# Chain of states: half of a step's outputs alternates with the next step's states, and one direction's sums move to ScalarE and GpSimd

## The chip, the cores and the metric

The kernel runs on one core of a Trainium2 chip. The metric is the device time of one execution in microseconds (us), the median of three runs. The core's engines are TensorE (PE; PEld is its weight load), VectorE (DVE), ScalarE (ACT), GpSimd (POOL) and SyncE (SP, which issues DMAs; ScalarE issues some too).

## What is computed

One layer of an encoder on two sequences, 512 and 2048 tokens of width 1024, in float32. Per token it has a recurrent mixer (RWKV-7, eight heads of 64, forwards and backwards), differential attention (four heads), a projection and a gate. The part that matters here is the scan of the recurrent mixer:

```python
def step(state, inp):
    r_t, w_t, k_t, v_t, a_t, b_t = inp
    sa = jnp.einsum('dbhij,dbhj->dbhi', state, a_t)
    state = (state * w_t[..., None, :] + sa[..., :, None] * b_t[..., None, :]
             + v_t[..., :, None] * k_t[..., None, :])
    y_t = jnp.einsum('dbhij,dbhj->dbhi', state, r_t)
    return state, y_t
...
_, ys = lax.scan(step, state0, xs)
y = jnp.moveaxis(ys[:, 0] + ys[::-1, 1], 0, 1)
```

The states of the two directions (d) are independent; their outputs are added at the end.

## The kernel before

The kernel works in phases with a barrier of all engines between them: `conv_phase` and `rest_phase` (projections), `unit_phase`, `chain_phase`, two `attention_phase`s (512, then 2048 tokens) and `output_phase`. Both sequences lie one after the other in 20 chunks of 128 tokens, 4 and 16. `unit_phase` has brought each chunk into the form "new state = M x old state + own part, output = R x old state + local part", for four pairs of heads (g) and two directions. M, R and the own part of pair 0 lie in DRAM (`carry`, 128 KB a chunk and direction), those of pairs 1 to 3 on chip (`kept`); the local parts of the outputs lie in DRAM (`local`, 256 KB a chunk).

`chain_phase` runs the 20 steps. In step t direction 0 works on chunk t and direction 1 on the chunk that mirrors it in its sequence. A sequence's first half of steps finds both chunks untouched: their local parts are loaded to `ysum` (`local_in`) and the outputs added. In the second half (`last`) each chunk gets its second direction, and is then stored to `y`.

The work around the change, per step before:

- TensorE waits for the step's carry (`carry0` to `carry3`, a ring of four buffers `cb`) and for the state (`h_evac`). It issues 16 products of 64x64 by 64x64 (line 1656, to the bank `hb`) for the new states: d, g and half of the partitions h, on the tiles of the array where rows and columns are both half h. Then it issues 16 products of 64x64 by 64x128 (line 1662, to the banks `yb`, one for each direction, two of each in turn), on the tiles where rows are half h and columns the other. Each product is two instructions in the trace, called passes here.
- VectorE adds the own part to the new states in three instructions (lines 1634 and 1636; `h_evac`), then waits for the outputs (`y_ready`) and adds both directions' banks to `ysum` (line 1645; `y_evac`). At a sequence's start it clears the state (line 1631).
- SP loads the carry of step t when step t-4's sums are both done (line 1594, `y_evac`), and behind the last of them `ident` and the first parts of the attention's operands (`following.load`, lines 1690 to 1694: `at_qz`, `at_kT`, `at_v`).
- ScalarE only issues DMAs: the local parts of step t+3 once step t's states are done (line 1610, `h_ready`), and the stores of `y` after the sums of a `last` step (line 1620). GpSimd only makes the position table of the next phase (`following.places`).

The state buffers `H`, the carry ring and the attention's first table `at_wide` are set up ahead. The phase ends when every queue is through, and the barrier lets the attention begin (line 2097 for TensorE, line 1910 for SP's load of `at_lv`).

Of the kernel before, what the change touches and what calls it, by code (L numbers as in the profile page):

```python
# [5 lines left out]
ALU = mybir.AluOpType  # L6
# [12 lines left out]
P = 128  # L19
# [1542 lines left out]
def chain_phase(nc, units, tokens, sequences, carry, local, kept, y, following, ident, ident_d):  # L1562


    G = RW_WIDTH // P
    NCH = tokens // P
    with Phase(nc, "ch") as ph:
        cb = [units.carry_in] + [units.room[:, 512 * i:512 * i + 512].rearrange("p (d n) -> p d n", d=2) for i in range(3)]
        H = [units.room[:, 1536 + 512 * i:2048 + 512 * i].rearrange("p (u c) -> p u c", c=64) for i in range(2)]
        ysum = ph.sb("ysum", [P, NCH, G * P])  # L1570
        hb = ph.banks("hb", 2)
        yb = ph.banks("yb", 4)
        s = {n: ph.sem(n) for n in ("carry1", "carry2", "carry3", "h_ready", "h_evac", "y_ready", "y_evac", "first_stored", "ident")}
        s["carry0"] = units.carried
        ph.sems.append(units.carried)
        loaded = [ph.sem(f"local{c}") for c in range(NCH)]
        block = ph.ctx.enter_context(nc.Block())
        carry_v = carry.rearrange("c p d n -> c d p n")
        local_v = local.rearrange("(g c) p k n -> c k p g n", g=G)
        steps = [(i, first, t, (t, 2 * first + count - 1 - t), t - first >= count // 2)  # L1580
                 for i, (first, count) in enumerate(sequences) for t in range(first, first + count)]

        def carry_at(t, chunk, rows, d, g, a, b):
            if g == 0:
                return cb[t % 4][rows, d, a:b]
            return kept[rows, (g - 1) * NCH + chunk[d], d, a:b]

        @block.sync
        def _(sp):
            for i, first, t, chunk, last in steps:  # L1590
                if t >= 4:
                    sp.wait_ge(s["y_evac"], 2 * t - 6)
                for d in range(2 if t else 0):
                    sp.dma_start(cb[t % 4][:, d, :], carry_v[chunk[d]][d]).then_inc(s[f"carry{t % 4}"], 16)
            sp.dma_start(ident[:, :], ident_d).then_inc(s["ident"], 16)
            for part in range(4):
                following.load(sp, part)
            sp.wait_ge(s["ident"], 16)

        @block.gpsimd  # L1600
        def _(pool):
            following.places()

        @block.scalar
        def _(act):
            def local_in(step):
                i, first, t, chunk, last = step
                if not last:
                    for c in chunk:
                        act.dma_start(ysum[:, c, :].rearrange("p (g t) -> p g t", t=P), local_v[c][0]).then_inc(loaded[c], 16)  # L1610
            for step in steps[0:3]:
                local_in(step)
            for i, first, t, chunk, last in steps:
                if t + 3 < NCH:
                    act.wait_ge(s["h_ready"], t + 1)
                    local_in(steps[t + 3])
                if last:
                    act.wait_ge(s["y_evac"], 2 * t + 2)
                    for c in chunk:
                        act.dma_start(y[c], ysum[:, c, :]).then_inc(following.s["y_stored"] if i else s["first_stored"], 16)  # L1620
            act.wait_ge(s["first_stored"], 16 * sequences[0][1])

        @block.vector
        def _(dve):
            for part in range(8):
                following.distances(dve, part)
            for i, first, t, chunk, last in steps:
# [12 lines left out]
                if last:  # L1640
                    dve.wait_ge(s["y_evac"], 2 * t)
                for d in range(2):
                    c = chunk[d]
                    dve.wait_ge(loaded[c], 16)
                    nc.vector.tensor_tensor(ysum[:, c, :], yb[2 * (t % 2) + d][:, :], ysum[:, c, :], ALU.add).then_inc(s["y_evac"], 1)

        @block.tensor
        def _(pe):
            for i, first, t, chunk, last in steps:
                pe.wait_ge(s[f"carry{t % 4}"], 32 * (t // 4) + 32)  # L1650
                pe.wait_ge(s["h_evac"], t + i + 1)
                old = H[t % 2]
                units = [(d, g, h) for d in range(2) for g in range(G) for h in range(2)]
                for d, g, h in units:
                    hs, u = slice(64 * h, 64 * h + 64), G * d + g
                    ins = nc.tensor.matmul(hb[t % 2][hs, 64 * u:64 * u + 64], carry_at(t, chunk, hs, d, g, P, P + 64), old[hs, u, :], start=True, stop=True)
                ins.then_inc(s["h_ready"], 1)
                if t >= 2:
                    pe.wait_ge(s["y_evac"], 2 * t - 2)
                for d, g, h in units:  # L1660
                    hs, ys = slice(64 * h, 64 * h + 64), slice(64 - 64 * h, 128 - 64 * h)
                    ins = nc.tensor.matmul(yb[2 * (t % 2) + d][ys, P * g:P * g + P], old[hs, G * d + g, :], carry_at(t, chunk, hs, d, g, 0, P), start=True, stop=True)
                ins.then_inc(s["y_ready"], 1)


class Ahead:
# [1052 lines left out]
```

## Time and profile before

| | us |
|---|---|
| three timed runs | 3201.18, 3198.53, 3199.79 |
| their median | 3199.79 |
| the profiled execution | 3202.11 |
| its span, first to last instruction | 3200.4 |
| TensorE matmul busy | 3072.2 (96%) |
| VectorE busy | 2323.3 (73%) |
| ScalarE busy | 1469.0 (46%) |
| GpSimd busy | 829.3 (26%) |
| `chain_phase`, first state product to last store issued | 1894.3 to 1951.9 |
| mean granted TensorE clock | 0.984 of full speed |

The profile is one execution. Busy shares are over the whole span and say little of a stage that is 58 us long, so the rows below are of that stage. A timeline row gives the start in us, the duration in us, engine, line, operation, tiles and the number of instructions merged in it, and in brackets the engine's idle time before it with what ended it. Matmul durations include the way through the array, so rows overlap.

### The profile page before, as it was taken

Reading aid. Unit: us, or ns where it says so; the run is one execution under the profiler, and the core shown is the slowest. Engines: PE = TensorE matmul, PEld = TensorE weight load, DVE = VectorE, ACT = ScalarE, POOL = GpSimd, SP = SyncE. Lnnn points to the kernel's source line nnn. Section 1 sums busy time; section 2 is a strip of 40 time slices with the busy share of each in tenths; the row PEclk is TensorE's granted clock in tenths of the full one; section 3 lists DMA queues with packets and bytes.
Section 4 is the critical chain, followed back from the end, with each engine's and each line's share of the span. In section 5 each row is a group of like instructions: output and inputs, shape, how many; then the busy total and the mean of one; then the engine's idle time right before and its main releaser. Section 6 shows DMA issues by size and latency. Waiting matters only on the chain. (4 is left out here: it accounts for less than half of the span.)

```text
span 3200.4 us, 67961 instructions
## 1 busy us (share of the span) xinstructions
PE 3072.2 (96%) x26625; PEld 2072.3 (65%) x26625; DVE 2323.3 (73%) x4206; ACT 1469.0 (46%) x3409; POOL 829.3 (26%) x1147
## 2 busy tenths in 40 slices
PE   8999999999999999799999989899999989999998
PEld 6887887544444444588888876677777744444444
DVE  4676666589999998277676768788888968854444
ACT  4555554444344444344444424577777722213322
POOL 0333243400000000133333311344444422222211
PEclk9999999999999999899999998899999999999999
DMA  4444443821433422555545557200000165531211
GB/s 170 156 134 137 161 145 126 286 91 59 125 90 110 128 67 87 159 176 172 145 144 143 146 151 243 73 19 15 22 15 18 64 222 177 177 111 60 82 66 43
DMA packets 312299, 377.48 MB, mean 118 GB/s; under 512 B 121756, under 2 KB 233832, under 8 KB 309552
## 3 DMA queue, kind: packets, MB, share of 16 engines
q1 hardware_dynamic: 296832, 361.64, 35.4%
q10 hardware_dynamic: 15152, 11.50, 1.1%
q8 instruction: 214, 3.51, 0.5%
q14 instruction: 101, 0.83, 0.1%
HBM read 205.31 MB, written 167.77 MB: 117 GB/s over the span
## 5 line engine op out<-in xcount | busy, mean ns | idle before, releaser
L2097 PE MATMUL at_g<-at_kT,at_qz 64*128 64x512 f32 x1088 | 286.8, 614 | 14.0 <-PEq L44 8.7
L2123 PE MATMUL at_pb<-at_v,at_attT 64*128 64x128 f32 x4352 | 285.7, 279 | 5.4 <-ACT at_o L1981 3.2
L658 PE MATMUL cv_pj<-u_room,w 128*128 128x257 f32 x1248 | 280.2, 384 | 2.0 <-DVEq L491 1.1
L2123 PEld LDWEIGHTS at_pb<-at_v,at_attT 64*128 64x128 f32 x4352 | 264.2, 190 | 7.4 <-issue 7.2
L658 PEld LDWEIGHTS cv_pj<-u_room,w 128*128 128x128 f32 x1248 | 237.2, 191 | 46.6 <-issue 12.0
L1080 PE MATMUL rs_tm<-w,rs_uT 128*128 128x512 f32 x480 | 207.7, 592 | 0.0
L1973 ACT COPY at_attT<-at_tb 128x512 f32<-128x512 f32 (+1 forms) x288 | 146.7, 561 | 111.2 <-PE at_tb L2109 111.1
L1020 DVE TENSOR_TENSOR rs_tmp<-rs_tt,u_room 128x63 f32<-128x63 f32 (+20 forms) x189 | 169.7, 898 | 26.9 <-POOL rs_tt L907 21.2
L1080 PE MATMUL rs_tm<-w,x_pair 128*128 128x512 f32 x416 | 183.1, 600 | 6.3 <-PEq L44 6.3
L658 PE MATMUL cv_pj<-cv_uT,w 128*128 128x257 f32 x832 | 183.5, 379 | 0.0
L1022 DVE TENSOR_TENSOR rs_tt<-rs_tt,rs_tmp 128x63 f32<-128x63 f32 (+20 forms) x189 | 173.3, 917 | 6.5
L658 PEld LDWEIGHTS cv_pj<-cv_uT,w 128*128 128x128 f32 x832 | 156.3, 189 | 26.9 <-issue 4.6
L2097 PEld LDWEIGHTS at_g<-at_kT,at_qz 64*128 64x128 f32 x1088 | 121.6, 193 | 77.5 <-issue 49.4
L1080 PEld LDWEIGHTS rs_tm<-w,rs_uT 128*128 128x128 f32 x480 | 90.4, 190 | 110.0 <-issue 110.0
L176 POOL TENSOR_TENSOR pack_room<-cv_ak,cv_up 128x512 f32<-128x512 f32 x38 | 52.3, 1377 | 397.6 <-ACT full L390 397.6
L2334 ACT COPY fn_ops<-fn_tr 128x512 f32<-128x512 f32 x60 | 35.0, 583 | 248.9 <-PE fn_tr L2544 246.8
L1965 ACT ACTIVATE at_sca<-at_sca,at_nm 128x2048 f32<-128x2048 f32 (+1 forms) x64 | 107.8, 1684 | 88.2 <-DVE at_nm L2027 88.2
L2601 PE MATMUL fn_acc<-pack_room,fn_ops 128*128 128x512 f32 x320 | 147.1, 593 | 0.4 <-DVE fn_xh L2471 0.4
L1080 PEld LDWEIGHTS rs_tm<-w,x_pair 128*128 128x128 f32 x416 | 79.4, 193 | 104.2 <-issue 104.2
L2027 DVE CUSTOM_DVE_ANT_0 at_scb<-at_g,at_wide,at_mx 128x512 f32<-128x512 f32 x192 | 143.2, 746 | 0.0
L2601 PE MATMUL fn_acc<-at_kT,fn_ops 128*128 128x512 f32 x320 | 141.4, 594 | 0.8 <-issue 0.8
L337 ACT COPY cv_win<-cv_pj 128x257 f32<-128x257 f32 x120 | 44.6, 372 | 210.5 <-PE cv_pj L658 210.4
(378 smaller groups left out, 7184.1 us busy)
## 6 DMA issues: line engine op xcount, KB each, us to landing
scratch_packs<-pack_room SPq DMA_DIRECT2D x19, 2048.0 KB, 6.7
pack_room<-scratch_packs SPq DMA_DIRECT2D x54, 640.0 KB, 4.4
un_pk<-scratch_packs SPq DMA_DIRECT2D x25, 640.0 KB, 4.4
w<-in_w_in_dram SPq DMA_DIRECT2D x6, 2048.0 KB, 14.2
scratch_gate<-rs_tok_out SPq DMA_DIRECT2D x40, 256.0 KB, 2.5
scratch_q_kT<-rs_qk_out SPq DMA_DIRECT2D x40, 256.0 KB, 4.7
scratch_local<-un_local_out SPq DMA_DIRECT2D x80, 128.0 KB, 2.1
at_v<-scratch_gate SPq DMA_DIRECT2D x20, 512.0 KB, 6.2
```

The source lines that it names most:

```text
L176: engine.tensor_tensor(pk_of(k)[:, :, at:at + P], v, e, ALU.mult).then_inc(s[signal], 1)
L337: nc.scalar.copy(dst[0:rows_of(i), HALF * hf:HALF * hf + HALF], pj[n % 3][at:at + rows_of(i), 0:HALF]).then_inc(s["pj_evac"], 1)
L658: last = nc.tensor.matmul(pj[n % 3][0:r, 0:HALF], w[:, c, m * P:m * P + r], uT[b % 2][:, c, HALF * hf:HALF * hf + HALF], start=(c == 0), s ...
L1020: st.step(nc.vector.tensor_tensor(part, column, row, ALU.mult))
L1022: last = nc.vector.tensor_tensor(target, target, part, ALU.add)
L1080: last = nc.tensor.matmul(tm[n % 6][:, :], uT[b % 2][:, k, half], w[:, k, at:at + 512], start=(k == 0), stop=(k == KC - 1))
L1965: nc.scalar.activation(t[:, 0:S], t[:, 0:S], ACT.Exp, bias=nm[:, g % 2, m:m + 1], scale=-1.0, accum_out=rs[:, g % 2, m:m + 1]).then_inc(s[ ...
L1973: nc.scalar.copy(attT[g % 2][:, BR * r:BR * r + BR, half], tb[i][:, 0:64 * BR].rearrange("p (c q) -> p c q", q=64)).then_inc(s["tp_evac"], 1)
L2027: nc.vector.tensor_tensor_reduce(out=scores_of(g, m)[:, at:at + 512], in0=gb[m][:, 512 * i:512 * i + 512], in1=wide[:, away + at:away + at ...
L2097: nc.tensor.matmul(gb[m][:, c * 512:(c + 1) * 512], qz[n % 2][rows, h, :], kT[rows, h, at:at + 512], start=True, stop=True).then_inc(s["sc ...
L2123: last = nc.tensor.matmul(pb[i][:, 0:P], attT[g % 2][rows, c, :], v[rows, c, h * P:(h + 1) * P], start=(c == 0), stop=(c == count - 1))
L2601: last = nc.tensor.matmul(banks(g)[bank][:, :], ops[g % 2][:, a, k, :], rhs[:, k, :], start=(fresh and k == 0), stop=(k == Q - 1), skip_gr ...
```

## The change

TensorE issues, per step t, the eight output products of direction 0, then waits for the carry and the state of step t+1, and then alternates: two state products of step t+1, one output product of direction 1 of step t, eight times. `h_ready` (t+1) and `y_ready` (t) are given at the end of that block; before the loop the states of step 0 are made alone.

VectorE, per step t, makes the state additions (now also behind `y_ready` of step t-1) and then the sum of direction 0 of step t-1 (`y_added0`). Direction 1's bank is copied by ScalarE to a new tile `copied` (two buffers, `y_copied`) and added to `ysum` by GpSimd (`y_added1`). ScalarE issues the local loads of step t+3 after the copy of step t, and the stores of step t-1 behind them; both sums are waited for. SP's carry load of step t waits for `y_added0` of step t-4. The core of the diff (waits between the sums of chunks that mirror each other left out):

```diff
@@ sync
-                    sp.wait_ge(s["y_evac"], 2 * t - 6)
+                    sp.wait_ge(s["y_added0"], t - 3)
@@ scalar
             for i, first, t, chunk, last in steps:
+                act.wait_ge(s["y_ready"], t + 1)
+                if t >= 2:
+                    act.wait_ge(s["y_added1"], t - 1)
+                nc.scalar.copy(copied[:, t % 2, :], yb[2 * (t % 2) + 1][:, :]).then_inc(s["y_copied"], 1)
                 if t + 3 < NCH:
-                    act.wait_ge(s["h_ready"], t + 1)
                     local_in(steps[t + 3])
-                if last:
-                    act.wait_ge(s["y_evac"], 2 * t + 2)
-                    for c in chunk:
-                        act.dma_start(y[c], ysum[:, c, :])...
+                if t and steps[t - 1][4]:
+                    stores(steps[t - 1])
+            stores(steps[-1])
@@ vector
                 dve.wait_ge(s["h_ready"], t + 1)
+                if t:
+                    dve.wait_ge(s["y_ready"], t)
                 ...
                 ins.then_inc(s["h_evac"], 1)
-                dve.wait_ge(s["y_ready"], t + 1)
-                ...
-                for d in range(2):
-                    c = chunk[d]
-                    dve.wait_ge(loaded[c], 16)
-                    nc.vector.tensor_tensor(ysum[:, c, :], yb[2 * (t % 2) + d][:, :], ysum[:, c, :], ALU.add).then_inc(s["y_evac"], 1)
+                if t:
+                    added(t - 1)
+            added(NCH - 1)
@@ gpsimd
             following.places()
+            for i, first, t, chunk, last in steps:
+                pool.wait_ge(s["y_copied"], t + 1)
+                ...
+                nc.gpsimd.tensor_tensor(ysum[:, chunk[1], :], copied[:, t % 2, :], ysum[:, chunk[1], :], ALU.add).then_inc(s["y_added1"], 1)
@@ tensor
+            state_waits(steps[0])
+            for unit in units:
+                ins = state(steps[0], *unit)
+            ins.then_inc(s["h_ready"], 1)
+            for step in steps:
+                ...
+                if t >= 2:
+                    pe.wait_ge(s["y_added0"], t - 1)
+                    pe.wait_ge(s["y_copied"], t - 1)
+                for unit in units[:half]:
+                    out(step, *unit)
+                if following_step:
+                    state_waits(following_step)
+                for k in range(half):
+                    if following_step:
+                        for unit in units[2 * k:2 * k + 2]:
+                            ins = state(following_step, *unit)
+                    last_out = out(step, *units[half + k])
+                if following_step:
+                    ins.then_inc(s["h_ready"], 1)
+                last_out.then_inc(s["y_ready"], 1)
```

## Rows read from the trace of the kernel before

**Rows 1.** Timeline of TensorE, two steps: start, duration, engine, line, operation, tiles.

```profile
1929.50 0.33 PE L1656 MATMUL ch_hb<-pack_room 64*64 64x64 f32 x4
...
1930.53 0.82 PE L1662 MATMUL ch_yb<-kept,pack_room 64*64 64x128 f32 x12
...
1931.67 0.27 PE L1656 MATMUL ch_hb<-pack_room 64*64 64x64 f32 x2
...
1932.60 0.22 PE L1656 MATMUL ch_hb<-pack_room,kept 64*64 64x64 f32 x1
...
1933.58 0.82 PE L1662 MATMUL ch_yb<-kept,pack_room 64*64 64x128 f32 x12
1934.44 0.27 PE L1656 MATMUL ch_hb<-pack_room 64*64 64x64 f32 x2
```

**Rows 2.** Timeline of VectorE, the same two steps.

```profile
1929.51 1.29 DVE L1645 TENSOR_TENSOR ch_ysum<-ch_yb,ch_ysum 128x512 f32<-128x512 f32 x2 [0.16 <-PE ch_yb L1662]
1930.72 0.28 DVE L1634 TENSOR_TENSOR pack_room<-ch_hb,pack_room 128x128 f32<-128x128 f32 x1
1930.92 0.61 DVE L1636 TENSOR_TENSOR pack_room<-ch_hb,kept 128x192 f32<-128x192 f32 x2
1932.28 1.29 DVE L1645 TENSOR_TENSOR ch_ysum<-ch_yb,ch_ysum 128x512 f32<-128x512 f32 x2 [0.75 <-PE ch_yb L1662]
1933.48 0.28 DVE L1634 TENSOR_TENSOR pack_room<-ch_hb,pack_room 128x128 f32<-128x128 f32 x1
```

**Rows 3.** Stretches: length, busy of each engine (count), then clock, DMA share, GB/s.

```profile
1904.00:1926.00 22.00, 19.63 (x469) 18.84 (x464) 15.92 (x40) 0.00 (x0) 0.00 (x0) 0.92 1.03 308
...
1933.00:1950.00 17.00, 16.08 (x410) 15.19 (x406) 14.13 (x36) 0.00 (x0) 0.00 (x0) 1.00 0.89 305
...
1898.00:1927.80 29.80, 27.36 (x692) 26.35 (x690) 21.30 (x52) 0.00 (x0) 0.00 (x0) 0.94 0.90 269
```

**Rows 4.** Timeline of TensorE in an earlier phase, line 705 on four tiles.

```profile
101.14 1.04 PE L705 MATMUL cv_am<-pack_room 64*64 64x64 f32 x56
```

**Rows 5.** Single lines: count, ns min/median/max.

```profile
L1973 ACT COPY at_attT<-at_tb x288: 372/587/608, 1963.2 to 2565.7; 128x512 f32<-128x512 f32 x128, 128x256 f32<-128x256 f32 x16
L2298 POOL TENSOR_TENSOR fn_xh<-fn_xh,fn_m x30: 1260/1270/1280, 2595.6 to 2835.7; 128x512 f32<-128x512 f32 x30
```

**Rows 6.** Timelines of VectorE and ScalarE at the chain's start.

```profile
1898.78 1.29 DVE L1645 TENSOR_TENSOR ch_ysum<-ch_yb,ch_ysum 128x512 f32<-128x512 f32 x2 [1.59 <-PE ch_yb L1662]
...
1899.39 3.79 ACTq L1610 DMA_DIRECT2D ch_ysum<-scratch_local  x4
```

**Rows 7.** Timelines at the sequence boundary: VectorE's memset, TensorE two steps on.

```profile
1907.20 0.48 DVE L1631 MEMSET pack_room<- 128x512 f32 x1
...
1907.83 0.33 PE L1656 MATMUL ch_hb<-pack_room 64*64 64x64 f32 x4 [2.02 <-DVE pack_room L1631]
...
1914.38 0.33 PE L1656 MATMUL ch_hb<-pack_room 64*64 64x64 f32 x4
```

**Rows 8.** DMA issues: count, KB, us to landing; 1898.9 to 1924.5, then 1911.9 on, 1937 on.

```profile
ch_ysum<-scratch_local ACTq DMA_DIRECT2D x16, 256.0 KB, 5.3
pack_room<-scratch_carry SPq DMA_DIRECT2D x18, 128.0 KB, 4.0
scratch_y<-ch_ysum ACTq DMA_DIRECT2D x4, 256.0 KB, 4.8
...
pack_room<-scratch_carry SPq DMA_DIRECT2D x4, 128.0 KB, 4.8
...
pack_room<-scratch_carry SPq DMA_DIRECT2D x4, 128.0 KB, 3.7
```

**Rows 9.** Timelines at the chain's end: ScalarE, SyncE, VectorE.

```profile
1943.52 8.39 ACTq L1620 DMA_DIRECT2D scratch_y<-ch_ysum  x8
...
1946.26 4.64 SPq L1694 DMA_DIRECT2D at_v<-scratch_v_tok  x4
...
1959.93 0.29 DVE L2053 TENSOR_TENSOR at_lv<-at_lv 128x128 f32<-128x128 f32 x1 [0.19 <-DMA at_lv<-in_da_lambda_dram]
```

More of the change, by code:

```diff
@@ L1570, in chain_phase @@
         ysum = ph.sb("ysum", [P, NCH, G * P])
+        copied = ph.sb("copied", [P, 2, G * P])
         hb = ph.banks("hb", 2)
         yb = ph.banks("yb", 4)
-        s = {n: ph.sem(n) for n in ("carry1", "carry2", "carry3", "h_ready", "h_evac", "y_ready", "y_evac", "first_stored", "ident")}
+        s = {n: ph.sem(n) for n in ("carry1", "carry2", "carry3", "h_ready", "h_evac", "y_ready", "y_added0", "y_copied", "y_added1", "first_stored", "ident")}
         s["carry0"] = units.carried
@@ L1598, in _ @@
             sp.wait_ge(s["ident"], 16)
-        @block.gpsimd
-        def _(pool):
-            following.places()
         @block.scalar
@@ L1610, in local_in, with stores @@
                         act.dma_start(ysum[:, c, :].rearrange("p (g t) -> p g t", t=P), local_v[c][0]).then_inc(loaded[c], 16)
+            def stores(step):
+                i, first, t, chunk, last = step
+                act.wait_ge(s["y_added0"], t + 1)
+                act.wait_ge(s["y_added1"], t + 1)
+                for c in chunk:
+                    act.dma_start(y[c], ysum[:, c, :]).then_inc(following.s["y_stored"] if i else s["first_stored"], 16)
             for step in steps[0:3]:
@@ L1613, in _ @@
             for i, first, t, chunk, last in steps:
+                act.wait_ge(s["y_ready"], t + 1)
+                if t >= 2:
+                    act.wait_ge(s["y_added1"], t - 1)
+                nc.scalar.copy(copied[:, t % 2, :], yb[2 * (t % 2) + 1][:, :]).then_inc(s["y_copied"], 1)
                 if t + 3 < NCH:
-                    act.wait_ge(s["h_ready"], t + 1)
                     local_in(steps[t + 3])
-                if last:
-                    act.wait_ge(s["y_evac"], 2 * t + 2)
-                    for c in chunk:
-                        act.dma_start(y[c], ysum[:, c, :]).then_inc(following.s["y_stored"] if i else s["first_stored"], 16)
+                if t and steps[t - 1][4]:
+                    stores(steps[t - 1])
+            stores(steps[-1])
             act.wait_ge(s["first_stored"], 16 * sequences[0][1])
@@ L1626, in _, with added @@
                 following.distances(dve, part)
+            def added(t):
+                i, first, t, chunk, last = steps[t]
+                dve.wait_ge(s["y_ready"], t + 1)
+                if last:
+                    dve.wait_ge(s["y_added1"], 2 * first + sequences[i][1] - t)
+                else:
+                    dve.wait_ge(loaded[chunk[0]], 16)
+                nc.vector.tensor_tensor(ysum[:, chunk[0], :], yb[2 * (t % 2)][:, :], ysum[:, chunk[0], :], ALU.add).then_inc(s["y_added0"], 1)
             for i, first, t, chunk, last in steps:
@@ L1638, in _ @@
                 ins.then_inc(s["h_evac"], 1)
-                dve.wait_ge(s["y_ready"], t + 1)
-                if last:
-                    dve.wait_ge(s["y_evac"], 2 * t)
-                for d in range(2):
-                    c = chunk[d]
-                    dve.wait_ge(loaded[c], 16)
-                    nc.vector.tensor_tensor(ysum[:, c, :], yb[2 * (t % 2) + d][:, :], ysum[:, c, :], ALU.add).then_inc(s["y_evac"], 1)
+                if t:
+                    added(t - 1)
+            added(NCH - 1)
@@ L1647, in _ @@
+        @block.gpsimd
+        def _(pool):
+            following.places()
+            for i, first, t, chunk, last in steps:
+                pool.wait_ge(s["y_copied"], t + 1)
+                if last:
+                    pool.wait_ge(s["y_added0"], chunk[1] + 1)
+                else:
+                    pool.wait_ge(loaded[chunk[1]], 16)
+                nc.gpsimd.tensor_tensor(ysum[:, chunk[1], :], copied[:, t % 2, :], ysum[:, chunk[1], :], ALU.add).then_inc(s["y_added1"], 1)
         @block.tensor
@@ L1648, in _, with state, out @@
         def _(pe):
-            for i, first, t, chunk, last in steps:
+            units = [(d, g, h) for d in range(2) for g in range(G) for h in range(2)]
+            def state(step, d, g, h):
+                i, first, t, chunk, last = step
+                hs, u = slice(64 * h, 64 * h + 64), G * d + g
+                return nc.tensor.matmul(hb[t % 2][hs, 64 * u:64 * u + 64], carry_at(t, chunk, hs, d, g, P, P + 64), H[t % 2][hs, u, :], start=True, stop=True)
+            def out(step, d, g, h):
+                i, first, t, chunk, last = step
+                hs, ys = slice(64 * h, 64 * h + 64), slice(64 - 64 * h, 128 - 64 * h)
+                return nc.tensor.matmul(yb[2 * (t % 2) + d][ys, P * g:P * g + P], H[t % 2][hs, G * d + g, :], carry_at(t, chunk, hs, d, g, 0, P), start=True, stop=True)
@@ L1650, in _, with state_waits @@
+            def state_waits(step):
+                i, first, t, chunk, last = step
                 pe.wait_ge(s[f"carry{t % 4}"], 32 * (t // 4) + 32)
                 pe.wait_ge(s["h_evac"], t + i + 1)
[L1652 to L1656, printed above, removed]
@@ L1657, in _ @@
-                ins.then_inc(s["h_ready"], 1)
-                if t >= 2:
[L1659 to L1663, printed above, removed]
+            state_waits(steps[0])
@@ new lines, in _ @@
+            for unit in units:
+                ins = state(steps[0], *unit)
+            ins.then_inc(s["h_ready"], 1)
+            for step in steps:
+                t = step[2]
+                following_step = steps[t + 1] if t + 1 < NCH else None
+                if t >= 2:
+                    pe.wait_ge(s["y_added0"], t - 1)
+                    pe.wait_ge(s["y_copied"], t - 1)
+                half = len(units) // 2
+                for unit in units[:half]:
[10 more added lines that the diff above has]
+                last_out.then_inc(s["y_ready"], 1)
```

## The prediction

> **What bounds the kernel now.** I first place the change. It touches `chain_phase` alone, which fills 1894 to 1952 of a span of 3200.4 us, 1.8% of the kernel, so the question is how much of 58 us can go. Then I read one pair of steps on TensorE and on VectorE side by side. In [rows 1] two successive steps begin at 1929.50 and 1931.67, the third at 1934.44: 4.94 us for two, 2.47 us a step. In [rows 2] VectorE works through the same stretch: two sums (1.29), then three state additions (0.81 from 1930.72 to 1931.53), then it idles 0.75 us for the outputs, and so on. Neither engine is full. In every second step the new state is late because VectorE is still adding outputs (state products end 1932.82, state additions begin 1933.48); in the others VectorE waits for outputs. So the bound is the ring states, additions, states, with the output sums standing in its way; that is what the edit goes after.
>
> **A view of what is late next.** The DMA share is 1.03 over 1904 to 1926 at 308 GB/s, and 0.89 over 1933 to 1950 [rows 3]. Transfers are already at their limit in the steps that bring in the local outputs, and they hide because they are asked for three steps ahead.
>
> **Part 1, alternation on TensorE.** The same 32 state passes and 32 output passes per step are issued (each of the 16 + 16 products is two records). The states use the two diagonal 64x64 tiles, the outputs the two others. Output passes alone come two every 0.11 us (twelve in 0.82, of which the last lasts 0.27 [rows 1]), state passes take from 1931.67 to 1932.60 with an end at 1932.82: 1.15 us. Do four tiles run at once? Line 705, which fills all four tiles, says yes: 56 passes in 1.04 us [rows 4], (1.04 - 0.22)/55 = 15 ns a pass. So a block of 32 state passes and 16 output passes should take what its longer tile takes, 1.15 us (output tiles: 8 passes of 0.11 each, 0.87). The half of the outputs ahead of it (0.87) lies in the time in which VectorE makes the new state.
>
> **Part 2, VectorE's order.** Per step it now has three state additions and one sum, 0.81 + 0.69. It gains a wait for the previous step's outputs ahead of the state additions. Queued behind it are those additions, the sum and, by them, TensorE; the last output pass of a block ends with its last state pass, so I cost the wait at nothing. From the end of a block to VectorE is 0.05 (1933.58 + 0.82 = 1934.40 to 1934.45), from the last addition to TensorE 0.14 (1931.53 to 1931.67) [rows 1, 2]. A step is then 0.05 + 0.81 + 0.14 + 1.15 = 2.15 us instead of 2.47, if nothing else is late.
>
> **Part 3, ScalarE and GpSimd.** A 128x512 copy out of PSUM is 0.59 us, a 128x512 addition on GpSimd 1.27 (1.26 to 1.28) [rows 5]. Per step ScalarE has the copy and two DMA issues (four in 3.79 with waits [rows 6]; about 0.5 each), GpSimd one addition. Both fit into 2.15 with a second buffer between, so on the path they cost only at the end. On ScalarE the copy's wait for the outputs now stands ahead of the local loads; on SP the carry load of a step waits for VectorE's sum of four steps before. Both matter below.
>
> **Part 4, the sequence boundary.** Before, TensorE idles 2.02 us until the memset of the second sequence is done, and its granted clock falls to the lower level after that (a mean of 0.92 over 1904 to 1926 [rows 3]): two steps took 1907.83 to 1914.38 = 6.55 us instead of 4.94 [rows 7]. After, the boundary step adds VectorE's sum and memset to the ring, 0.69 + 0.48 + about 0.1 = 1.25, so idle is about 1.3; I take the clock as kept (if not: +1.6).
>
> **Part 5, the loads.** Call E(t) the end of step t's outputs and step t+1's states. E(0) stays 1898.8, set by step 0's outputs [rows 6]. E(1) = 1900.95. The first local load of the ring (step 4) is issued after the copy, at 1900.95 + 0.05 + 0.59 = 1901.6; before it was at 1899.39 [rows 6], released by the states. The carry load of step t is issued at E(t-4) + 0.05 + 0.81 + 0.69 + 0.05 = +1.6 and needed at E(t-2) + 1.0, so it may take 2p - 0.6 (the second of a pair, issued 0.4 later, 2p - 1.0). Before, step 15's was issued at 1930.80 and needed near 1936.6: 5.8 us. At p = 2.15 it has 3.7 and 3.3. Medians are 4.8 in the busy stretch and 3.7 when stores run [rows 8]. So in the busy stretch p follows the loads: (4.8 + 0.8)/2 = 2.8, longer than now.
> The same from the volume: 16 loads of 256 KB, 18 of 128 KB and 4 stores of 256 KB [rows 8] are 7.6 MB, 24.7 us at 308 GB/s. From 1901.6 that ends 1926.3, plus 2.0 from a transfer's turn to its landing (an estimate: 3.7, the shorter median of [rows 8], less 1.7 for the 512 KB of stores ahead of it) 1928.3, plus 0.05 and the block: E(11) is not before 1929.5. Gaps in the demand add to it; I take 1930.4. Bounds: 1929.5, and 1933.1 at 269 GB/s, the mean of 1898 to 1927.8 with its lull [rows 3]; 22 of those 30 us ran at 308, so I stay near that end. Without the limit E(11) would be 1898.8 + 11 x 2.15 + 1.25 = 1923.7. Before, the states of step 12 ended at 1930.65: 6.9 us of possible gain shrink to 0.25.
>
> **The sum.** After E(11): four steps of 2.15, three with stores at 2.4 (bounds 2.15 and, at the 4.8 of the busy stretch, 2.8), and a last one of outputs alone, 1.9: E(19) = 1930.4 + 8.6 + 7.2 + 1.9 = 1948.1, before 1949.2: -1.1. The tail: the last store issue ended 1943.52 + 8.39 = 1951.91 [rows 9], 2.7 after the outputs; now 0.05 + 0.59 + 0.1 + 1.27 + 0.1 + two issues of 0.5 = 3.1: +0.4. SP's loads for attention begin at E(15) + 1.6 = 1940.6, before 1940.7, so they end as before (1946.26 + 4.64 = 1950.9); the stores of y begin 2 us later (E(13) + 0.65 = 1935.3), and VectorE already waits 0.19 for `at_lv` [rows 9], so a later landing counts: +0.3, bounds 0 and 1.5. Net -0.4. The profiled execution took 3202.11 with a span of 3200.4, the three timed runs have the median 3199.79; on the median I forecast 3199.4. This case's own range is 3197.5 to 3205.
>
> **Rivals.**
> (a) The transfers keep up (carries overtake the local loads, which have slack). All steps run at 2.15: E(19) = 1898.8 + 18 x 2.15 + 1.25 + 1.9 = 1940.65, -8.5 + 0.4: 3191.7. For it: the share was 1.03 only while demand was queued. Against: carries there took as long as the larger loads, 4.8 against 5.3. A half of it (E(11) near 1926.5) gives 3195.5.
> (b) Slower: late carries leave TensorE idle in steps 5 to 12, and its clock falls as it did after the 2.02 us. Each fall costs 1.6; four of them and stores that end later, 3206.8. It decides from an idle of about 2 us in a step, that is p near 4 and carries of 7 us; at 2.8 the idle is 0.8.
> (c) The alternation does less than it says: a pass of one tile holds up the next of another. Fully serial halves of the block would be 1.15 + 0.87, and +0.87 in the eight steps that loads don't cover: 3206.4. Nothing in [rows 4] speaks for it. In a weaker form passes are issued no faster than on two tiles, 32 in 0.93 us, 30 ns [rows 1]: the block is 48 x 0.030 + 0.22 = 1.66, 0.5 longer, and eight steps give 3203.4; against it stand the 15 ns of [rows 4]. The Trainium skill (TensorE: Matmul & The Clock Gate, "Wait — 56ns, not 53.3ns?") has a rule of this kind: start to start of small matmuls doesn't fall below about 25 ns, by which the block would be 48 x 0.025 + 0.22 = 1.42 and the time 3201.6. The trace disagrees for passes on different tiles, with the same 15 ns.
>
> **How the numbers follow.** Forecast 0.53, half of (a) 0.17, (a) 0.12, (b) 0.11, (c) 0.07. Faster by over 0.2% (6.4 us, about what a measurement of this kernel can tell from no change) is (a), 0.12; slower is (b) and the strong form of (c), 0.12; the rest, 0.76, lies between. The range 3194 to 3206 leaves out (a), and (b) with strong (c) only in part.
>
> **What would show it.** Right: chain_phase steps near 2.15 at the start and after step 12, near 2.8 between, with TensorE's waits there put down to `pack_room<-scratch_carry`; E(11) near 1930; the last store issue within 1 us of 1951.9. Wrong: steps of 2.15 all through (then a), half clock inside the chain (then b), state passes slower than 58 ns inside the block (then c), or GpSimd additions above 2 us.

## The result, and the profile after

| | before | after |
|---|---|---|
| median of 13 timed runs each, us | 3200.64 | 3207.34 |
| lowest, highest | 3198.53, 3202.02 | 3204.51, 3210.0 |
| profiled execution, its span | 3202.11, 3200.4 | 3206.18, 3204.5 |
| first product to last output of the chain | 1894.3 to 1949.2 (54.9) | 1895.5 to 1954.2 (58.7) |

The ratio after to before is 1.0020, 95% interval 1.0011 to 1.0028: 6.7 us slower, where 3199.4 (3194 to 3206) was forecast. Of the 4.1 us between the two profiled spans the chain makes 3.8 (it starts 1.2 later already, after unchanged code; what follows gives 0.9 back). The other 2.6 us of the 6.7 are the two profiled executions' own places around their medians.

The step itself came out nearly as worked out. VectorE's timeline of three undisturbed steps, to be held against [rows 2]:

```profile
1908.25 0.29 DVE L1651 TENSOR_TENSOR pack_room<-ch_hb,pack_room 128x128 f32<-128x128 f32 x1 [1.45 <-PE ch_yb L1683]
...
1910.52 0.29 DVE L1651 TENSOR_TENSOR pack_room<-ch_hb,pack_room 128x128 f32<-128x128 f32 x1 [0.85 <-PE ch_yb L1683]
1910.72 0.61 DVE L1653 TENSOR_TENSOR pack_room<-ch_hb,kept 128x192 f32<-128x192 f32 x2
1911.25 0.68 DVE L1640 TENSOR_TENSOR ch_ysum<-ch_yb,ch_ysum 128x512 f32<-128x512 f32 x1
1912.78 0.29 DVE L1651 TENSOR_TENSOR pack_room<-ch_hb,pack_room 128x128 f32<-128x128 f32 x1 [0.85 <-PE ch_yb L1683]
```

A step takes 2.27 us (1908.25, 1910.52, 1912.78), against 2.47 before. But only some of the steps do. Two stretches in the form of [rows 3], and the waits of 1897 to 1957 (engine, tile, line, what for; us in total, times, longest):

```profile
1913.00:1929.00 16.00, 11.55 (x266) 10.48 (x261) 6.28 (x20) 2.92 (x5) 5.54 (x6) 0.79 0.97 283
1929.00:1955.00 26.00, 20.62 (x592) 18.08 (x592) 14.02 (x38) 5.85 (x10) 12.60 (x11) 1.00 0.69 220
```

```profile
DVE pack_room L1651 <- PE ch_yb L1683: 28.1, 19, 4.2
PEld ch_hb L1678 <- issue: 10.2, 18, 1.6
...
PEld ch_hb L1678 <- DMA pack_room<-scratch_carry: 2.9, 2, 1.5
PEld ch_yb L1683 <- issue: 2.5, 2, 2.0
```

Between 1913 and 1929 the granted clock is 0.79, a mean of half (1.2 GHz) and full (2.4): it is at half from 1920.0 to 1926.9. Two carries are waited for, 2.9 us. And TensorE waits on "issue": for nothing that the profile shows. Most of the 18 waits before state products are the usual 0.41 for VectorE, and the longest, 1.6, is the sequence boundary's; all but one (0.77 at 1948.2) of the other longer ones stand in the middle of a block. TensorE's timeline at two of them:

```profile
1937.47 0.28 PE L1678 MATMUL ch_hb<-pack_room,kept 64*64 64x64 f32 x3
1938.13 0.32 PE L1683 MATMUL ch_yb<-kept,pack_room 64*64 64x128 f32 x1 [0.39 <-issue]
...
1942.65 0.24 PE L1678 MATMUL ch_hb<-pack_room,kept 64*64 64x64 f32 x2
1943.85 0.27 PE L1678 MATMUL ch_hb<-pack_room,kept 64*64 64x64 f32 x1 [0.96 <-issue]
```

No semaphore, no transfer of data, no full bank is at that place; between two products of the same block nothing is waited for in the program. What the stalls have in common is their distance. The five stretches from the end of one stall to the end of the next, with the count of matmuls and of weight loads in brackets:

```profile
1920.93:1927.55 6.61, 6.58 (x126) 6.38 (x126) 2.83 (x8) 1.17 (x2) 2.53 (x2) 0.55 0.90 246
1927.55:1932.97 5.43, 4.35 (x126) 3.76 (x126) 2.83 (x8) 1.17 (x2) 2.54 (x2) 1.00 0.52 154
1932.97:1938.12 5.15, 4.31 (x126) 3.75 (x126) 2.83 (x8) 1.17 (x2) 2.54 (x2) 1.00 0.27 80
1938.12:1943.85 5.72, 4.35 (x126) 3.79 (x126) 2.83 (x8) 1.17 (x2) 2.54 (x2) 1.00 0.86 284
1943.85:1949.48 5.64, 4.47 (x126) 3.85 (x126) 2.83 (x8) 1.17 (x2) 2.54 (x2) 1.00 0.83 271
```

126 + 126 each time, with the four semaphore instructions of two steps 256. The DMA part of the profile has a queue for just that; its rows of 1935.5 to 1936.9 hold

```profile
q1 hardware_dynamic: 136, 0.12, 26.2%
q8 instruction: 1, 0.02, 5.8%
```

one packet of 16384 bytes, 256 instructions of 64. It starts at 1935.58, and the stalled instruction goes at 1938.13. The six packets ahead of the stalls start 2.3 to 2.55 us before the stall's end, and 2.6 to 6.2 us after the previous packet's first instruction was issued. So TensorE runs out of instructions at a packet's border: 2.09, 0.29, 0.86, 0.61, 1.18 and 0.69 us from one instruction's start to the next, 5.7 in sum. The trace of before has borders at every 256th instruction too, near the end of every second step's states, and no gap over 0.1 us there. Two stretches of it from border to border, in which TensorE is busy nearly throughout:

```profile
1925.31:1930.26 4.95, 4.91 (x132) 4.70 (x128) 4.05 (x11) 0.00 (x0) 0.00 (x0) 1.00 0.48 130
1930.26:1935.15 4.89, 4.85 (x134) 4.64 (x131) 3.98 (x11) 0.00 (x0) 0.00 (x0) 1.00 0.35 99
```

There 258 instructions take 4.94 us [rows 1], here two steps of 2.27 have 260.

### The profile page after: what moved, and what is told of

Read it like the earlier page. It is cut to its first block and busy times, and to the rows that moved or that the text cites. A ratio compares the mean times of both kernels' runs of the same rounds, so it can differ in the third digit from the quotient of the medians.

```text
span 3204.5 us, 68061 instructions
## 1 busy us (share of the span) xinstructions
PE 3061.9 (96%) x26625; PEld 2059.6 (64%) x26625; DVE 2310.2 (72%) x4186; ACT 1479.4 (46%) x3429; POOL 852.8 (27%) x1167
## 5 line engine op out<-in xcount | busy, mean ns | idle before, releaser
L2650 PE MATMUL fn_acc<-at_v,fn_ops 128*128 128x512 f32 x320 | 140.6, 592 | 0.0
```

Of the source, the lines that this page charges most:

```text
L2650: last = nc.tensor.matmul(banks(g)[bank][:, :], ops[g % 2][:, a, k, :], rhs[:, k, :], start=(fresh and k == 0), stop=(k == Q - 1), skip_gr ...
```

## The experiments

Three theories. **S**: TensorE's instruction packets arrive late. **C**: late carries, and the clock that falls after them. **V** (and D, for the copies): the transfers, or the other engines' parts, whoever waits for them. Each run has the kernel before beside it on the same chip; differences are to that. The table's chain runs from the first product's weight load to the last output; stalls are gaps of 0.25 us or more, from one instruction's start to the next, at a packet's border.

| run | chain | stalls (sum) | carry waits (times) | time minus before's |
|---|---|---|---|---|
| before | 54.9 | 0 | 0.5 (1) | |
| after | 58.7 | 6 (5.7) | 2.9 (2) | +6.7 |
| e1 after, 64 instructions ahead | 56.0 | 3 (2.5) | 9.2 (10) | +10.0 (6.8 of it ahead of the chain) |
| e2 before, 64 instructions ahead | 57.5 | 5 (2.2) | 0 | +10.3 (6.8 ahead of the chain) |
| e3 alternation alone | 61.2 | 0 | 15.0 (10) | +5.7 |
| e4 division alone | 54.2 | 3 (3.6) | 0 | +0.6 |
| e5 after, six carry buffers | 62.8 | 9 (11.3) | 0 | +8.8 |
| e6 after, no local loads | 50.7 | 0 | 5.6 (7) | -1.6 |
| e7 division, loads six ahead | 52.1 | 3 (3.8) | 1.6 (1) | -1.6 |
| e8 after, six buffers, loads six ahead | 64.3 | 8 (11.5) | 0 | +9.6 |
| e9 after, six buffers, no local loads | 50.5 | 1 (2.2) | 0 | -2.7 |
| e10 before, no local loads | 54.0 | 0 | 0 | +0.3 |
| e11 division, no local loads | 47.8 | 1 (0.4) | 0 | -2.8 |
| e12 before, loads six ahead | 55.6 | 1 (0.5) | 0 | -0.2 |
| e13 after, carries freed by the outputs | 64.0 | 9 (12.9) | 0 | +7.8 |
| e14 e7, attention loads between carries | 55.7 | 4 (5.8) | 1.3 (1) | +2.6 |
| e15 e4, attention loads between carries | 58.1 | 4 (5.6) | 2.3 (1) | +3.3 |

The chains are of one execution each, the times are medians, whose ratios have 95% intervals of about 0.1% (3 us) either way. Clear of no change are the change itself, e1, e2, e3, e5, e8, e13 and, just, e15 (1.0002 to 1.0020), all slower, and e11, faster (0.9980 to 0.9997); the rest can't be told from before. A chain's length and its stalls tell more of the mechanism, but as one execution: e13's was the slowest of its seven (3213.2, median 3208.9), e11's 2.6 us under its median.

**e1 and e2: does the place in the instruction stream matter?** Ahead of TensorE's loop, in both kernels:

```diff
+            for _ in range(64):
+                pe.sem_inc(s["pad"], 1)
```

> The changed kernel with 64 more TensorE instructions (semaphore increments of 51 ns each, in the wait for the first memset, where TensorE idles over 3 us) ahead of the chain, so that every later instruction lies 64 places further in the program. In the trace of the changed kernel five stalls of 0.6 to 2.1 us inside the block stand exactly 256 instructions apart, each ending 2.3 to 2.5 us after a 16384-byte instruction transfer (256 x 64 bytes) begins. Theory S, supply at a rate: a packet is fetched one ahead and 256 instructions can't be had in less than about 5 us; then the stalls move 64 instructions towards the start of the block, keep their sizes (sum 4 to 6 us), and the time stays at 3205 to 3209. Theory S', supply by place: the stall is long because the 70 instructions before it are issued in a burst; then, with the wait for VectorE among them, the stalls fall under half (sum below 2.5) and the time to 3202 to 3204.5. Theory C, the late carries and the clock: nothing in the places of the stalls depends on the count of instructions; they stay after the same products, time 3205 to 3209.

> The kernel before with the same 64 instructions ahead of its chain. Its packets' boundaries lie at the end of the state products and show no stall over 0.1 us, at 4.94 us for 258 instructions. Theory S (rate): no stall over 0.3 us again, time 3199.5 to 3202. Theory S' (place): boundaries now at the start of the states, after more idle time: no stall either, same time; a stall that appears here would speak for the place. Theory C: no change.

The 64 increments did not hide: issued back to back they go 150 ns apart (1890.74 to 1900.37), so the chain starts 6.8 us later and the times are no measure of the rest. The stalls are: in e1 they stand 64 instructions earlier in the block, at every 256th again, and three are left of six, 2.5 us. In e2 the kernel before, which had none, gets five, 2.2 us in sum, and its chain is 2.6 longer. The largest:

```profile
1935.24 0.60 PE L1664 MATMUL ch_yb<-kept,pack_room 64*64 64x128 f32 x7
1936.49 0.38 PE L1664 MATMUL ch_yb<-kept,pack_room 64*64 64x128 f32 x3 [0.65 <-issue]
```

That the stalls go with the count of instructions, and not with products or data, is shown by both. The place counts (S'), but in e1 what the stalls gave up, 3.2 us, came back as carries, 9.2 us in ten waits for 2.9 in two: a second thing is late by as much.

**e3 and e4: the two halves of the change, each alone.** e3 keeps TensorE's alternation and gives both sums back to VectorE:

```diff
-                nc.vector.tensor_tensor(ysum[:, chunk[0], :], yb[2 * (t % 2)][:, :], ysum[:, chunk[0], :], ALU.add).then_inc(s["y_added0"], 1)
+                for d in range(2):
+                    c = chunk[d]
+                    dve.wait_ge(loaded[c], 16)
+                    nc.vector.tensor_tensor(ysum[:, c, :], yb[2 * (t % 2) + d][:, :], ysum[:, c, :], ALU.add).then_inc(s["y_evac"], 1)
```

e4 keeps ScalarE's copy and GpSimd's addition and gives TensorE its old order back (states of a step, then its outputs; VectorE's sum straight behind the state additions of the same step).

> TensorE's alternation alone: both sums stay on VectorE (two of 0.65 between the state additions and the next block, 1.3 beside a block of 1.2), no copy, no GpSimd addition, local loads released by the states as before. Theory S: TensorE's instructions are those of the changed kernel, so the stalls of 0.6 us and more at every 256th are there again (sum 3 to 6 us); without the GpSimd tail about 0.5 less: 3204 to 3208. Theory D, the copies and GpSimd additions (and the loads queued behind the copies) cost the time: 3197 to 3201, with steps of 2.27 throughout. Theory C: carries are released 0.65 later than in the changed kernel, its waits grow: 3206 to 3210.

> The division of the sums alone: TensorE's order is that of before (32 state products, then 32 output products), one direction's sum on VectorE, the other's copied by ScalarE and added by GpSimd. Theory S: TensorE's instructions aren't asked for faster than about 256 in 4.7 us, stalls stay below 0.5 us; steps 2.3 to 2.47, tail +0.5: 3197 to 3201. Theory D: 3203 to 3208, with TensorE waiting for the copies. Theory C: loads and carries are queued behind the same copies as in the changed kernel; if they alone set the time, it is 3203 to 3207.

TensorE's waits in e3, 1897 to 1957:

```profile
PEld ch_hb L1662 <- DMA pack_room<-scratch_carry: 15.0, 10, 3.1
PEld ch_hb L1662 <- issue: 2.5, 7, 0.5
```

The alternation alone costs 5.7 us, as much as the whole change within the scatter, and all of it shows as carries; no packet is late. The waits stretch 256 instructions to 5.4 us and more in seven of nine places, which leaves the packets time. S failed here, C held. The cause is the order: a step's sums now follow the next step's state additions, a block later, and SP asks for the carry of four steps on only after them. The division alone (0.6, interval of the ratio 0.9993 to 1.0011) costs nothing: D falls. It has no wait for a carry, and in its second half TensorE is busy all through (16.00 of 16 us, at 4.28 us for 256 instructions and 4.33 for two steps), but three packets came late in the first:

```profile
1913.57 0.39 PE L1676 MATMUL ch_hb<-pack_room,kept 64*64 64x64 f32 x7
1916.16 0.33 PE L1676 MATMUL ch_hb<-pack_room,kept 64*64 64x64 f32 x4 [2.20 <-issue]
```

**e5 and e13: carries in time.** e5 has six buffers, e13 keeps four and frees them by the outputs:

```diff
-                    sp.wait_ge(s["y_added0"], t - 3)
+                    sp.wait_ge(s["y_ready"], t - 3)
```

> The changed kernel with six carry buffers instead of four, so that a carry is asked for two steps (some 4.5 us) earlier. Theory C (late carries and the clock that falls after them are the chief loss): the waits for carries, 2.4 to 2.9 us in the changed kernel, go to under 0.5 and the half clock inside the chain with them; 3199 to 3203. Theory S (TensorE's instruction packets arrive late): the stalls at every 256th instruction stay, 4 to 6 us in sum; 3204 to 3207. Theory V (the volume of transfers in the first half sets the end, whoever waits for it): carry waits turn into waits of VectorE and GpSimd for local outputs or into later packets, E(11) stays within 1 us; 3204 to 3208.

> The changed kernel, four carry buffers, but SP waits for TensorE's outputs of the step (the last readers of a buffer) instead of VectorE's sum that follows a block later, so a carry is asked for some 1.5 us earlier. If the order of VectorE's work (sum behind the next state additions) is what makes carries late, the waits for them (2.9 us in 2) fall below 0.5. Theory S: the queue is then fuller and packets later, as with six buffers, stalls sum to 7 us or more: 3207 to 3210. Theory C: stalls stay near 5 us, the half clock inside the chain goes: 3203 to 3206.

Both take every wait for a carry away, so the release behind the sum was what made them late. Both are no faster than the change (8.8 and 7.8 slower than before): the packets are late instead, 11.3 and 12.9 us, in nine of ten borders. Here the waits of e5:

```profile
PEld ch_hb L1678 <- issue: 16.5, 23, 3.4
PEld ch_yb L1683 <- issue: 2.7, 3, 2.1
```

C falls as the chief cause. Its half clock didn't go with the carry waits either: the granted clock is 0.50 over 1921.1 to 1924.4 and 1951.8 to 1955.1 in e5 and over 1907.6 to 1910.9 and 1924.7 to 1928.0 in e13, each time in or within 2 us behind a packet's stall of 1.2 us or more. So here the clock fell behind late packets alone. What the carries gain in place, the packets lose; that both go through the same DMA engines would explain it, but the trace doesn't show it.

**e6, e9, e10, e11: fewer transfers.** No local outputs are loaded; one chunk, loaded once, stands in for all:

```diff
-            for step in steps[0:3]:
-                local_in(step)
+            act.dma_start(base[:, :].rearrange("p (g t) -> p g t", t=P), local_v[0][0]).then_inc(loaded[0], 16)
...
-                nc.vector.tensor_tensor(ysum[:, chunk[0], :], yb[2 * (t % 2)][:, :], ysum[:, chunk[0], :], ALU.add).then_inc(s["y_added0"], 1)
+                other = ysum[:, chunk[0], :] if last else base[:, :]
+                nc.vector.tensor_tensor(ysum[:, chunk[0], :], yb[2 * (t % 2)][:, :], other, ALU.add).then_inc(s["y_added0"], 1)
```

> The changed kernel without its 32 loads of local outputs (one chunk is loaded once and stands in for all in the sums, so the local part of the result is wrong): the same instructions on TensorE, about 4 MB less to transfer. Theory S with packets late because the transfers queue: the stalls fall below 1.5 us in sum, carries are in time, steps are 2.27 throughout, and the chain takes 46 to 48 us from its first product to its last instead of 58.6: 3195 to 3198. Theory S with a fixed rate of fetching (256 instructions in about 5 us at best): stalls of 0.4 to 0.6 us in every second step stay, chain 50 to 52: 3198.5 to 3201. If neither transfers nor fetching were the cause, the chain stays near 58.

> The changed kernel without the loads of local outputs (as in e6, so the local part of the result is wrong) and with six carry buffers: both kinds of late transfer taken away. If transfers, as carries and as instruction packets, are the whole of what the steps lost, every step is 2.27 but the boundary's 3.4, and the chain from TensorE's first product to its last takes 46 to 47 us (58.6 in the changed kernel, 50.7 without the local loads): 3194.5 to 3197. If asking for carries earlier makes packets late by itself, stalls of over 0.5 us at every 256th instruction come back and the chain stays at 49 to 51: 3198 to 3201.

> The kernel before without the loads of local outputs (that part of its result is wrong). If the alternation and the division are worth something only where transfers allow it, this one hardly moves: steps stay 2.47, the 2.0 us before the second sequence's memset too, chain 53 to 55 us (54.8 with the loads): 3199 to 3202. If before was held by transfers as well, it falls to a chain of 50 or less, 3195 to 3198.

> The division of the sums alone, without the loads of local outputs (that part of the result is wrong): what TensorE's order of before takes per step when VectorE has one sum and no transfer is late. In the second half of e4 two steps took 4.28 us. If that holds throughout, chain 44.5 to 46.5, below the alternation's 46 to 47: 3193 to 3196, and the alternation has nothing to add to the division. If its steps are 2.4, chain 49 to 51: 3197 to 3200.

(There are 20 such loads, 5 MB; the 32 and the 4 MB of the first expectation are miscounted.) In the change no engine waits for a local output (its waits of 1897 to 1957 have none), so it is their traffic alone that e6 takes away. TensorE's waits before the chain's products in e6, 1897 to 1957:

```profile
PEld ch_hb L1671 <- issue: 5.7, 11, 1.6
PEld ch_hb L1671 <- DMA pack_room<-scratch_carry: 5.6, 7, 1.8
```

The 1.6 is the boundary's again and the other ten are the usual 0.41: with TensorE's instructions unchanged, every stall of the change is gone, and the packets start 0.5 to 2.0 us after the previous border (one 0.2 ahead of it), where those ahead of the change's six stalls took 2.6 to 6.2. So the packets were late because of the other transfers, though not how these hold them up; that is the decisive run for S. Carries are still late, 5.6 us in seven waits, as their release is. e9 takes that away too. 256 of its instructions, and 256 of e11's, from border to border (two steps have 260):

```profile
1917.32:1921.81 4.49, 4.09 (x138) 3.66 (x132) 2.83 (x8) 1.17 (x2) 2.50 (x3) 1.00 0.40 120
```

```profile
1918.53:1922.81 4.28, 4.28 (x134) 4.28 (x130) 2.78 (x9) 1.11 (x3) 2.53 (x2) 1.00 0.39 124
```

From one step's state additions to the next's, the alternation's steps are 2.27 and the division's 2.17 when no transfer is late. e9's chain is 50.5 and not 46 to 47 for two reasons: the start, which the expectation counted at full pace, and a stall of 2.2 at 1939.8. SP, now through with the carries earlier, has begun on the attention's loads by then (from 1933.7; the DMA share is 0.98 over 1935.3 to 1939.6), which is the likely cause, but was not tested. Before hardly moves without the loads (54.9 to 54.0, e10): its packets and carries were in time anyway. So without these loads the division is worth 6 us of chain in the profiled executions (54.0 to 47.8) and 3.1 us between the medians of e10 and e11, and the alternation adds nothing to it (50.5, or 48.3 without the last stall).

**e7, e8, e12: the transfers begun earlier.** Local outputs six steps ahead instead of three, on the division, on the change with six buffers and on before:

```diff
-            for step in steps[0:3]:
+            for step in steps[0:6]:
...
-                if t + 3 < NCH:
-                    local_in(steps[t + 3])
+                if t + 6 < NCH:
+                    local_in(steps[t + 6])
```

> The division of the sums alone (TensorE's order of before), with local outputs asked for six steps ahead instead of three, so that the transfers of the first half begin earlier: the DMA share was 0.55 over 1890 to 1905 and 0.97 after that without it. Theory V: the share over 1893 to 1905 rises to 0.9, the first half ends 2 to 4 us earlier and the stalls (2.4, 0.35, 0.85 us) shrink: 3198 to 3201. If the order of the loads makes carries late instead, 3203 to 3206.

> The changed kernel with six carry buffers and local outputs six steps ahead. Theory V: E(11) 2 to 5 us earlier than in the changed kernel, 3200 to 3204. Theory S: the packets meet fuller queues at the start and emptier ones from step 8 on; stalls in the second half (0.6 to 1.2 us each) stay, as transfers are few there already; 3203 to 3206. Theory C: as with six buffers alone, 3199 to 3203.

> The kernel before with local outputs asked for six steps ahead instead of three, nothing else: does e7's gain (chain 52.1 against 54.8) come from the earlier loads alone? Before's steps aren't held by transfers by its waits (one of 0.5 us for a carry), so no change: chain 54 to 56, 3200.5 to 3203. If the division gave nothing and the earlier loads all of it, chain 52 and 3198 to 3200. If the fuller queue makes instruction packets late here too, stalls of 0.5 us and more appear at every 256th instruction: 3203 to 3206.

e7's DMA share in the stretches 1893 to 1905 and 1913 to 1929:

```profile
1893.00:1905.00 12.00, 10.93 (x254) 10.61 (x251) 6.13 (x17) 2.34 (x4) 3.87 (x4) 0.86 1.14 314
...
1913.00:1929.00 16.00, 13.88 (x414) 13.74 (x411) 8.61 (x24) 3.51 (x6) 8.38 (x7) 1.00 0.62 198
```

It moves the load to the front (e4 has 0.66 in the first stretch, and 0.76 over 1896.3 to 1908.3, which lies in its later chain as that stretch does in e7's), and the chain is 2.8 us shorter than before's. This is the fastest of the kernels that compute all of the result: 3199.66 against 3201.26, ratio 0.9996 (0.9987 to 1.0005), which is no proven gain over before, though about 8 us under the change. On before the earlier loads do nothing (e12), on the change with six buffers nothing good (e8): 9.6 us over before, stalls 11.5.

**e14 and e15: the attention's loads between the carries.** In e7 the outputs end 4.5 us earlier than before, but attention begins only 2.4 earlier (1.8 of either is its chain's earlier start), and SP's last issue for it is held until 1949.3:

```profile
1942.86 6.47 SPq L1715 DMA_DIRECT2D at_v<-scratch_v_tok  x3
```

```diff
-            sp.dma_start(ident[:, :], ident_d).then_inc(s["ident"], 16)
-            for part in range(4):
-                following.load(sp, part)
+                if t == NCH - 9:
+                    sp.dma_start(ident[:, :], ident_d).then_inc(s["ident"], 16)
+                if t >= NCH - 7 and (NCH - 1 - t) % 2 == 0:
+                    following.load(sp, 3 - (NCH - 1 - t) // 2)
```

> The division of the sums with local outputs six steps ahead (e7), and SP's four groups of loads for attention put between the last carries (after those of steps 13, 15, 17 and 19) instead of behind all of them. In e7 the outputs ended 4.5 us earlier than before, but SP's last issue for attention held until 1949.3 and attention began only 2.4 earlier. If that queue is what ate the rest, attention begins 1.5 to 2.5 us sooner after the last output and the time is 3196.5 to 3199. If the loads make carries or packets of the second half late instead, stalls and carry waits of over 1 us in sum appear there: 3199.5 to 3203.

> The same with local outputs three steps ahead, as in the division alone (e4, 3202.7). If the loads for attention are what held its end, 3199 to 3201.5; if the transfers of the first half are (stalls of 2.4, 0.35 and 0.85 us there), no change from e4: 3201.5 to 3203.5.

Neither gains: 2.6 and 3.3 us over before (ratios 1.0000 to 1.0018 and 1.0002 to 1.0020). From the last output to the first attention product it is now 4.4 us (6.2 in e7, 5.1 in e4), as hoped, but the chain is 3.6 and 3.9 us longer. In e14 the second half's transfers are at their limit and two packets are late there, 1.05 and 1.26:

```profile
1929.00:1945.00 16.00, 14.06 (x398) 13.55 (x390) 8.84 (x25) 3.67 (x7) 7.61 (x7) 1.00 1.03 342
```

## Why the prediction was wrong

**The step that failed is the sum behind part 5**: "four steps of 2.15, three with stores at 2.4, and a last one". It let each step take its own work, a carry or a store, and had no term for the supply of TensorE's instructions. From E(11) to the last output the steps took 20.6 us (1933.55 to 1954.15) instead of 17.7. Three stalls at packet borders, 0.61 + 1.18 + 0.69 = 2.5, and 0.35 more at one wait before a block, whose cause is not shown, are the 2.9; the undisturbed steps of 2.27, between the 2.15 and the 2.4, cancel. The term was missing ahead of E(11) too: over the whole chain six late packets took 5.7 us, and the last output came at 1954.15 instead of 1948.1. e6, in which no packet is late, shows that they belong to the loss: its chain is 8.0 us shorter than the change's.

**Part 5 up to E(11).** That loads in the first half keep the edit's gain was right (without the local ones, e6, the chain is 50.7). E(11) was forecast at 1930.4, within 1929.5 to 1933.1; it came at 1933.55, less the 1.2 of the later start 1932.4. That this lies in the range is partly luck, as it did not come by steps of 2.8 that wait for carries: two such waits (2.9 us), three late packets (3.2 us, the first one 2.09) and two steps at half clock (1.9 us more, the packet of 0.29 among it) did it, between steps of 2.27.

**Part 1.** 1.15 was forecast for the block; 1.21 is what is left of a step's 2.27 after 0.09 + 0.82 + 0.15. (1.21 - 0.22)/47 = 21 ns from pass to pass: rival (c) is out in both forms, if the four tiles don't quite keep the 15 ns of [rows 4]. The floor of 25 ns that the Trainium skill states (TensorE: Matmul & The Clock Gate, "Wait — 56ns, not 53.3ns?") doesn't hold across tiles here either. **Part 2** held: the wait for the outputs costs nothing by itself, 0.09 from the block to VectorE. That VectorE's sum moves behind the additions, and with it the release of the carries, part 5 had as "+1.6"; it expected waits from that in every step of the busy stretch, where the change has two. e3, in which both sums stand ahead of the release, has ten, 15 us.

**Part 3** held: the copy 585 ns, the addition 1.268 us, neither on the path; e4 confirms it. The tail came as worked out: from the last output's end to the last store issue 3.3 us (1954.15 to 1957.41), 3.1 forecast. **Part 4** held at the boundary: the step takes 3.40, 1.13 more than another, and the clock stayed at full speed there (1.00 over 1905 to 1913, where before fell to half).

**Rival (b)** gave nearly the right time, 3206.8, by luck: its mechanism is not what happened. The clock did fall, once, not four times: behind two carry waits of 1.5 and 1.4 and in the stall of 2.09, at 1920; the two steps that follow at half clock take 3.41 and 3.0, 1.9 us more than 2.27 each. But e5 and e13, without a single wait for a carry, are as slow.

**What the trace of before could have told.** It shows the instruction packets as a queue of their own, the borders at every 256th instruction, and how little is to spare: its packets start 0.6 to 2.9 us after the previous border, against 4.94 us for 258 instructions. The 2.3 us or so that a packet needs from there can be read only from the stalls of the change; the shortest in before, without a stall, is 2.6. A change that asks for 260 in 4.3, and at the same time brings the data transfers closer together, had to be priced on that. The Trainium skill describes the mechanism (Runtime: NRT & Kernel Launch, "Instruction fetch mechanics"): blocks of 16 KiB or 256 instructions, the next fetched by a DMA queue while the current one runs. The traces agree with that to the instruction. That section of the Trainium skill calls the cost of a border mostly hidden; here it was hidden in before and 5.7 us in after, so the measurement decides.

**Open.** Why packets start late in the change's second half, where its DMA share is 0.27 to 0.86 between borders, is not settled: e6 has none late in that half and e7, at a share of 0.62, recovers after its worst stall in one packet. It isn't always the traffic of the moment: the packet of 1935.58 starts 2.6 us after its border, and over 1934.5 to 1935.5 the DMA share is 0.00. A border late in a dense run of products seems to be worse than one early in it: in e1 the borders move towards the start of the block and three of six stalls go, in e2 from the end of the states to the end of the outputs and five come. But e1's carry waits also stretch the time between borders, so that isn't shown. What starts a fetch can't be seen in the trace.

## What to carry to other kernels

Count the instructions as well as the time: where a stage of small products is made faster, divide its instructions by 256, look for the instruction packets among the DMA queues and see how long one needs from the previous border to its use. When a step is reordered, follow what releases the next transfers: an addition put behind another one delays every load that waits for it. And where the transfers are near their limit, moving one earlier made another late here (e5, e13, e14); taking traffic away shortened the chain (e6), and beginning it in a less busy stretch shortened the division's (e7), though by medians neither is a proven gain over before.

## What the hardware showed that was not expected

- TensorE stood still for 0.3 to 3.4 us at borders 256 instructions apart (six of ten in the change, nine of ten in e5 and e13) while all its data were there; at such a stall it took 2.2 us or more in every run from the packet's start to its first instruction.
- 64 semaphore increments in a row on TensorE took 150 ns each (9.6 us), though each lasts 51 ns in the trace.
- The same instructions shifted by 64 places made a kernel without a stall lose 2.2 us to five of them (e2): instructions added ahead of a stage can change its time.
